# A gathered and dense expert layer: head 1 scored earlier, dots of group 0 moved, dense picks in six groups, seven slots for the last V rows, final norms interleaved

## What was changed

Six things change together. Head 1's queries and scores for blocks 0 and 1 are computed between the mixes of the last blocks and copied into the ring that selection reads, with no trip through DRAM; head 1's other half is scored beside head 0's (`half_query`, `half_scores`), and a fourth slot holds query weights. VectorE's dots of group 0 stand between its norms, and not behind them. The 16 dense choices are made in groups 2 to 7, not 2 to 8, and `dense_weights` follows group 8, not 9; ScalarE's bundles stand at other tiles of the U stream. In the last 32 V rows the ring has seven slots, the four U slots among them. The last norms are split into `normalise2` and `finish` and interleaved, with the scaling on ScalarE.

```diff
@@ -287,10 +288,12 @@
         s_fin = sem("result_ready")
-        dense_in = {2: 3, 3: 3, 4: 2, 5: 2, 6: 2, 7: 2, 8: 2}
+        s_lr = sem("ln2_scale_ready")
+        s_nm = sem("ln2_normalised")
+        dense_in = {2: 3, 3: 3, 4: 3, 5: 3, 6: 2, 7: 2}
         dense_of, order, stage_at = {}, [], {}
...
@@ -298,28 +301,36 @@
                 for q in range(4):
-                    at_row = 10 + q if n == 1 else (4 * c_ + q) * TOPK // (4 * len(chosen))
+                    at_row = 4 + q if n == 1 else 2 * q if len(chosen) == 1 else (4 * c_ + q) * TOPK // (4 * len(chosen))
                     stage_at.setdefault(TOPK * n + at_row, []).append((len(order) + c_, which, q))
...
         load_at = {}
-        for j in range(len(order)):
-            r = TOPK + 6 if j == 0 else TOPK + 12 if j == 1 else reads_at[j - 2] + 5
+        for j in range(2, len(order)):
+            r = TOPK + 14 if j == 2 else reads_at[j - 2] + 5
             load_at.setdefault(r, []).append(j)
...
             return (n // 2, n % 2) if kind == "F" else (n // 2, 2 + n % 2)
-        def bundle_after(n):
-            return 20 * (n - 2) + 2
+        bundle_after = {2: 9, 3: 33, 4: 57, 5: 81, 6: 102, 7: 123}
+        TAIL = TOPK * (NF - LAG)
+        def v_slot(row):
+            if row < TAIL:
+                return v_ring[:, row % RV, :], s_v[row % RV], row // RV + 1
+            k = (row - TAIL) % (RU + RV)
+            return rings[:, D * k:D * (k + 1)], s_vt[k], (row - TAIL) // (RU + RV) + 1
         def u_bank(i):
-            return bank[(4, 5, 2, 3, 0, 1, 6, 7)[i % 8]]
-        LAST_DENSE = 9
+            return bank[(i + 4) % 8]
+        LAST_DENSE = 8
         WT = 256
...
@@ -429,19 +440,21 @@
             sp.dma_start(skeys[0], keys_t[0]).then_inc(s_sk[0], 16)
+            sp.wait_ge(s_job, n_first + 6)
+            sp.dma_start(wq[1], wq_tiles[1]).then_inc(s_wq[1], 16)
             sp.wait_ge(s_wop, NB)
-            sp.dma_start(wq[1], wq_tiles[1]).then_inc(s_wq[1], 16)
             sp.dma_start(wq[2], wq_tiles[2]).then_inc(s_wq[2], 16)
+            sp.dma_start(wq[3], wq_tiles[3]).then_inc(s_wq[3], 16)
             sp.wait_ge(s_job, len(jobs))
             sp.dma_start(skeys[1], keys_t[1]).then_inc(s_sk[1], 16)
-            for h in range(3, HEADS):
+            for h in range(4, HEADS):
                 sp.wait_ge(s_qp, h)
-                sp.dma_start(wq[h % 3], wq_tiles[h]).then_inc(s_wq[h % 3], 16)
+                sp.dma_start(wq[h % 4], wq_tiles[h]).then_inc(s_wq[h % 4], 16)
             for i in range(2 * NKEYS):
...
                 elif i < RS:
-                    sp.wait_ge(s_qp, 2 + HEADS)
+                    sp.wait_ge(s_qp, 3 + HEADS)
                 else:
...
@@ -501,18 +514,31 @@
                 if row == RV - 1:
-                    pool.wait_ge(s_sc, 3)
+                    pool.wait_ge(s_sc, 4)
                     pool.nop(nofuse=True)
-                if row >= RV:
+                k = row - TAIL
+                if 0 <= k < RU:
+                    pool.wait_ge(s_dot, TOPK * NF - RU + k + 1)
+                    pool.nop(nofuse=True)
+                elif 0 <= k < RU + RV:
+                    pool.wait_ge(s_vu, max(r for r in range(TAIL) if r % RV == k - RU) + 1)
+                    pool.nop(nofuse=True)
+                elif k >= 0:
+                    pool.wait_ge(s_vu, row - RU - RV + 1)
+                    pool.nop(nofuse=True)
+                elif row >= RV:
                     pool.wait_ge(s_vu, row - RV + 1)
                     pool.nop(nofuse=True)
-                gather(v_ring[:, row % RV, :], peer_v, idx[:, n % 4, s:s + 1], s_v[row % RV])
+                slot_, landed, _ = v_slot(row)
+                gather(slot_, peer_v, idx[:, n % 4, s:s + 1], landed)
             def load_scores(j):
                 h, b = scores_of_choice(order[j])
-                pool.wait_ge(s_scp[h % 2], 16 * (h // 2 + 1))
-                if j >= 2:
-                    pool.wait_ge(s_scr, 2 + j - 1)
+                if h < 2:
+                    pool.wait_ge(s_scp[0], 32)
+                else:
+                    pool.wait_ge(s_scp[h % 2], 16 * (h // 2 + 2 * (1 - h % 2)))
+                pool.wait_ge(s_scr, 2 + j - 1)
                 pool.dma_start(sc_ring[:, j % 2].rearrange("p a n -> p (a n)"), sc_d[h, b]).then_inc(s_scl[j % 2], 16)
...
@@ -701,17 +727,26 @@
                 act.wait_ge(s_sc, 3 + h)
-                if h >= 2:
-                    act.wait_ge(s_scp[h % 2], 16 * (h // 2))
-                if h == 0:
-                    copy(stage[0][:, 2:4, :], pb[:, 0:512].rearrange("p (b n) -> p b n", b=2)).then_inc(s_sce, 1)
-                    act.wait_ge(s_sce, 1)
-                    act.dma_start(sc_d[0, 2:4].rearrange("b p n -> p b n"), stage[0][:, 2:4, :]).then_inc(s_scp[0], 16)
-                else:
-                    ps = pb if h % 2 == 0 else pd
-                    copy(stage[h % 2].rearrange("p b n -> p (b n)"), ps[:, :]).then_inc(s_sce, 1)
-                    act.wait_ge(s_sce, h + 1)
-                    act.dma_start(sc_d[h].rearrange("b p n -> p b n"), stage[h % 2]).then_inc(s_scp[h % 2], 16)
+                if h != 3:
+                    act.wait_ge(s_scp[h % 2], 16 * (h // 2 + 1 - 2 * (h % 2)))
+                ps = pd if h % 2 == 0 else pb
+                copy(stage[h % 2].rearrange("p b n -> p (b n)"), ps[:, :]).then_inc(s_sce, 1)
+                act.wait_ge(s_sce, h)
+                act.dma_start(sc_d[h].rearrange("b p n -> p b n"), stage[h % 2]).then_inc(s_scp[h % 2], 16)
+            def dense_scores_copy():
+                act.wait_ge(s_sc, 4)
+                copy(stage[0].rearrange("p b n -> p (b n)"), pb[:, :]).then_inc(s_sce, 1)
+                act.wait_ge(s_sce, 1)
+                for h in range(2):
+                    act.dma_start(sc_d[h, 2:4].rearrange("b p n -> p b n"),
+                                  stage[0][:, 2 * h:2 * h + 2, :]).then_inc(s_scp[0], 16)
+            def half_query(n, ps, dst):
+                act.wait_ge(s_qp, n)
+                copy(dst, ps[:, :].rearrange("p (a t) -> p a t", a=2)[:, :, 0:DT]).then_inc(s_qe, 1)
             ln_root(1)
...
@@ -723,30 +758,33 @@
             ln_root(3)
+            act.wait_ge(s_sc, 2)
+            half_query(3, pc, qT0[:, :, 0:DT])
             turned(2)
+            act.wait_ge(s_sc, 3)
+            copy(sc_ring[:, :, :, :].rearrange("p s a n -> p (s a n)"), bank[6]).then_inc(s_f23, 1)
             ln_root(4)
             turned(3)
-            act.wait_ge(s_qp, 3)
-            copy(qT0[:, :, DT:SEQ], pc[:, :].rearrange("p (a t) -> p a t", a=2)[:, :, 0:DT]).then_inc(s_qe, 1)
+            half_query(4, pc, qT0[:, :, DT:SEQ])
             mod_rows(range(6, 8))
...
             act.dma_start(gate2_d, gate2).then_inc(s_g2p, 16)
-            query_copy(1)
-            scores_copy(0)
-            for h in range(2, HEADS):
+            half_query(5, pa, qTs[1][:, :, DT:SEQ])
+            dense_scores_copy()
+            query_copy(2)
+            bundle(0)
+            for h in range(3, HEADS):
                 query_copy(h)
                 scores_copy(h - 1)
-                if h == 3:
-                    bundle(0)
                 if h == 5:
...
             scores_copy(HEADS - 1)
-            act.wait_ge(s_scp[0], 16 * HEADS // 2)
-            act.wait_ge(s_scp[1], 16 * HEADS // 2)
+            act.wait_ge(s_scp[0], 16 * (HEADS // 2 + 1))
+            act.wait_ge(s_scp[1], 16 * (HEADS // 2 - 1))
             for i in range(NKEYS):
                 for n in range(2, LAST_DENSE):
-                    if bundle_after(n) == i:
+                    if bundle_after[n] == i:
                         bundle(n)
...
@@ -773,7 +811,11 @@
             for b in range(NB):
-                ln_root(NB + b + 1)
+                act.wait_ge(s_lv, NB + b + 1)
+                nc.scalar.activation(stds[:, b % 2:b % 2 + 1], mvs[:, b % 2, 1:2], ACT.Sqrt).then_inc(s_ls, 1)
+                act.wait_ge(s_lr, b + 1)
+                nc.scalar.activation(ln2t[b % 2], ln2t[b % 2], ACT.Identity, bias=shifts[:, b % 2:b % 2 + 1],
+                                     scale=rstds[:, b % 2:b % 2 + 1]).then_inc(s_nm, 1)
         @block.vector
...
@@ -987,7 +1029,10 @@
                 if q == 0:
-                    dve.wait_ge(s_scl[j % 2], 16 * (j // 2 + 1))
+                    if j < 2:
+                        dve.wait_ge(s_f23, 1)
+                    else:
+                        dve.wait_ge(s_scl[j % 2], 16 * (j // 2))
                     top16(scores[:, 0, :], best[:, 0, :], besti[:, 0, :], rest[:, 0, :])
...
@@ -1032,9 +1077,9 @@
             def weigh(n, s):
-                row = TOPK * n + s
-                dve.wait_ge(s_v[row % RV], 16 * (row // RV + 1))
-                y, v, coef = yf[:, n % 2, :], v_ring[:, row % RV, :], expof[:, n % 4, s:s + 1]
+                v, landed, times = v_slot(TOPK * n + s)
+                dve.wait_ge(landed, 16 * times)
+                y, coef = yf[:, n % 2, :], expof[:, n % 4, s:s + 1]
```

(134 more changed lines are left out.)

## The computation

```python
x  = _layernorm(alpha * x + (1.0 + gate1) * y_mix, ln1_g, ln1_b)
h2 = x * (1.0 + scale2) + shift2
y_ffn = _peer(h2, peer_wq, peer_subkeys, peer_u, peer_v)
x  = _layernorm(alpha * x + (1.0 + gate2) * y_ffn, ln2_g, ln2_b)

def _peer(h, ...):                       # 8 heads, 2 x 128 keys, 16384 experts, top 16
    q = (t @ peer_wq).reshape(ntok, 8, 2, 128)
    s = jnp.einsum('thpd,hpnd->thpn', q, peer_subkeys)
    s1, i1 = lax.top_k(s[:, :, 0], 16)
    s2, i2 = lax.top_k(s[:, :, 1], 16)
    cand = s1[..., :, None] + s2[..., None, :]          # 16 x 16 per token and head
    top, pos = lax.top_k(cand, 16)
    idx = take(i1 * 128 + i2, pos)
    gate = softmax(top)
    a = gelu(einsum('thkd,td->thk', peer_u[idx], t))
    return einsum('thk,thkd->td', gate * a, peer_v[idx])
```

## Where the time went without the edit

| what | before |
|---|---|
| median of 3 runs | 1658.55 us (1649.33 to 1660.18) |
| profiled execution, time | 1653.49 us |
| profiled execution, span | 1651.5 us |
| PE busy | 1397.3 us (85%) |
| DVE busy | 1213.4 us (73%) |
| ACT busy | 271.9 us (16%) |
| POOL busy | 661.3 us (40%) |
| DMA, software queue | 274.50 MB, 75744 packets |
| DMA, main hardware queue | 194.65 MB, 59334 packets |
| mean granted TensorE clock | 0.933 |

### Profiler output for the unedited kernel

One profiled execution on the slowest core, in us unless ns is written; L12 is line 12 of the kernel. 1 busy time (PEld: TensorE's weight loads), 2 busy tenths in 40 slices (PEclk: granted clock), 3 DMA queues, 4 the chain that ended last, 5 costly groups with the idle time before them and its releaser, 6 DMA issues.

```text
span 1651.5 us, 16290 instructions
## 1 busy us (share of the span) xinstructions
PE 1397.3 (85%) x5067; PEld 910.8 (55%) x5067; DVE 1213.4 (73%) x2476; ACT 271.9 (16%) x614; POOL 661.3 (40%) x580
## 2 busy tenths in 40 slices
PE   2999999899985979899899913778999988999940
PEld 2474767455565868788788803665444433444410
DVE  4731554465798888998999899998777767766458
ACT  2313101002202020211111014883000000000000
POOL 1005000043864444445545464003556565665340
PEclk8999999999997989999999956999999998999975
DMA  9945011278897989999999986004999999999971
GB/s 342 398 153 178 26 38 52 89 259 292 263 390 263 362 314 376 376 381 386 370 379 384 378 325 233 1 1 177 405 408 407 409 408 409 409 406 408 333 245 64
DMA packets 139276, 474.65 MB, mean 287 GB/s; under 512 B 15051, under 2 KB 31221, under 8 KB 135093
## 3 DMA queue, kind: packets, MB, share of 16 engines
q0 software_dynamic: 75744, 274.50, 44.8%
q1 hardware_dynamic: 59334, 194.65, 30.8%
q10 hardware_dynamic: 4112, 4.46, 0.8%
HBM read 464.90 MB, written 8.65 MB: 287 GB/s over the span
## 4 chain that ended last, share of the span: by engine, by line
DVE 50%; DMA 21%; PE 16%; issue 7%; DVEq 3%; POOL 2%; ACT 0%; POOLq 0%
DMA rings<-in_peer_v,idx 17%; DVE yf L1041 13%; DVE rings L1020 12%; PE pa L1190 6%; DVE temps L1067 4%; PE pb L1314 2%; DVE big L1078 2%; DMA rings<-in_peer_u,idx 2%; DVE temps L932 2%; PE pb L1190 2%; DVE temps L936 2%; DVE temps L930 2%; DVE temps L933 2%; POOL rings L488 1%; DVE temps L938 1%
## 5 line engine op out<-in xcount | busy, mean ns | idle before, releaser
L488 POOL DMA_INDIRECT rings<-in_peer_v,idx x256 | 302.4, 1181 | 524.4 <-DVE yf L1041 483.5
L1041 DVE SCALAR_TENSOR_TENSOR yf<-rings,temps,yf 128x1024 f32<-128x1024 f32 x254 | 325.7, 1282 | 99.7 <-DMA rings<-in_peer_v,idx 99.4
L488 POOL DMA_INDIRECT rings<-in_peer_u,idx x256 | 286.9, 1121 | 278.1 <-DVE idx L970 117.9
L1020 DVE CUSTOM_DVE_ANT_0 rings<-rings,h2f 128x1024 f32<-128x1024 f32 x256 | 321.4, 1258 | 99.4 <-DMA rings<-in_peer_u,idx 78.1
L1449 PE MATMUL pb<-hT 128*128 128x256 f32 x512 | 120.4, 396 | 33.8 <-ACT big L755 33.8
L1477 PE MATMUL pa<-rings,big 128*128 128x512 f32 x256 | 122.3, 600 | 14.7 <-DMA rings<-in_peer_v 13.9
L1449 PEld LDWEIGHTS pb<-hT 128*128 128x128 f32 x512 | 102.0, 200 | 50.1 <-issue 34.9
L1449 PE MATMUL pd<-hT 128*128 128x256 f32 x512 | 116.1, 386 | 13.0 <-ACT big L755 13.0
L1477 PE MATMUL pb<-rings,big 128*128 128x512 f32 x256 | 120.4, 593 | 0.0
L1477 PE MATMUL pa<-hT,big 128*128 128x512 f32 x256 | 120.3, 592 | 0.0
L1477 PE MATMUL pb<-hT,big 128*128 128x512 f32 x256 | 120.3, 592 | 0.0
(11 more groups left out here) (206 smaller groups left out, 1673.0 us busy)
## 6 DMA issues: line engine op xcount, KB each, us to landing
rings<-in_peer_ut SPq DMA_DIRECT2D x64, 512.0 KB, 6.7
hT<-in_peer_ut SPq DMA_DIRECT2D x64, 512.0 KB, 6.9
rings<-in_peer_v SPq DMA_DIRECT2D x64, 512.0 KB, 6.8
hT<-in_peer_v SPq DMA_DIRECT2D x64, 512.0 KB, 6.8
big<-in_w_mod SPq DMA_DIRECT2D x24, 1024.0 KB, 9.9
big<-in_w_in SPq DMA_DIRECT2D x12, 1024.0 KB, 5.8
big<-in_wq_tiles SPq DMA_DIRECT2D x8, 1024.0 KB, 6.9
big<-in_w_out SPq DMA_DIRECT2D x1, 4096.0 KB, 16.4
```

The source lines that it names most:

```text
L488: pool.indirect_dma_start(ring, None, table[:, :], bass.IndirectOffsetOnAxis(ap=idx_col, axis=0)).then_inc(landed, 16)
L1020: nc.vector.tensor_tensor_reduce(out=u, in0=u, in1=h2f[:, n % 2, :], scale=1.0, scalar=0.0, op0=ALU.mult, op1=ALU.add, accum_out=dots[:, n ...
L1041: nc.vector.scalar_tensor_tensor(out=y, in0=v, scalar=coef, in1=y, op0=ALU.mult, op1=ALU.add).then_inc(s_vu, 1)
```

## Measured

Run time went down by 3.8%.

| what | after |
|---|---|
| median of 4 runs | 1591.72 us (1589.58 to 1597.28) |
| before, in the same comparison | 1655.8 us (1649.33 to 1660.18) |
| ratio to before | 0.9621, 95% interval 0.9578 to 0.9665 |
| profiled execution, time and span | 1597.28 us, 1595.4 us |
| busy: PE, DVE, ACT, POOL | 1387.8, 1213.6, 281.0, 664.0 us |

What follows compares the result with a forecast made beforehand. VectorE was taken to pace up to the weighting and full DMA engines the last stage: weighting ends near 1063 us, plus 502 us to the last weighing, plus about 29 us of norms, span 1594, about 1600 us measured, between 1572 and 1636.

Steps and rivals of the forecast that it cites:

- a sum of 1594: Whole kernel: the last weighing at 1565 us plus about 29 us of norms gives a span of 1594 us.
- The norms: After the last weighing: 36 falls to about 29 us, one norm done ahead, the others no longer waiting for each root.
- The weighting starts earlier: Start of the dense half's weighting: near 942 us from 1014, by 52 us of schedule and 20 us at the front.
- The reason given for the front: Front: 7 to 9 us waits for single group 0 U rows, some 50 us, filled by dots between norms; 20 us counted.
- Most of the earlier start is given back: Last stage: most of the 52 us returns, as 32 more rows make 201 MB, 492 us at 408 GB/s, against 451 us.
- The last stage: Weighting's end to last weighing: DMA engines full for 492 us plus 10 us, 502 us, from 1063 to 1565 us.
- The seven slots: Near the end: three V slots left the DMA at 327 GB/s; seven keep it fuller, so only 10 us is added.
- The way it could have ended slower: Dots waiting for gathers delay norms, queries and U stream; extra rows cost 2.1 us each, 67 us; 1672 us in all.

## Review

### Why the prediction was right, and the steps in it that were not

The forecast was 1600 us, between 1572 and 1636; the kernel takes 1591.72 us, 0.9621 of before (0.9578 to 0.9665). The profiled span came out at 1595.4 us against a sum of 1594. That closeness is luck: two misses of some 15 us cancel, as shown below, and the profiled execution is the slowest of four, the others having spans of 1588 to 1591 us.

**The main cause.** Two things make the time, and they are about equal. First, the front: VectorE gets to group 2 at 384.5 us instead of 416.6, and with the old front put back the kernel took 1624.88 us, 33 us more. It needs both of its parts: with only the dots moved, in the kernel before, the time was 1654.44 us against 1655.33, and with only the dots put back, in the kernel after, 1624.32 us. Second, the seven slots for the last 32 V rows: with three slots put back and nothing else, 1624.42 us, also 33 us more. The new dense schedule, the most visible move in the trace, is worth nothing: put back in the kernel after, the time was 1591.78 us, and made alone in the kernel before, 1654.55 us against 1655.33.

The 33 us are differences of medians, and the intervals leave each open by some 9 us either way (an estimate from the intervals of the ratios). The traces price the parts lower, and there they add up. The front is 26 us at the last dot (1533.1 with the old front, 1507.2 after). The slots are 25 us in the last rows (83 us with three, 58 with seven). The schedule, made in the kernel before, is 1 us (last dot 7 us later, last rows 8 us shorter). The norms are 3 us (below). That is 55 of the 56 us between the two profiled spans. Single executions differ by a few microseconds, so that each part is open by as much; undone in the kernel after, the schedule comes out at 6 us the other way in the traces, and at nothing by the medians. The norms had no run of their own.

**The weighting starts earlier: the group right, the front too small.** The start of the weighting of the dense half was put at 942 us from 1014, one group (52 us) and 20 us at the front. It came at 930.9 us. The group was worth 51.0 us, right; the front 32, not 20. The weighting was also taken as 121 us long, from a reading of its end before at 1135 us; it ended there at 1130.8 us and takes 117 us in both kernels.

**The reason given for the front: wrong.** The prediction read waits of 7 to 9 us for single U rows of group 0, some 50 us in all, and had them won back by dots of group 0 that stand between the norms instead of behind them. These were transfer times on the chain of waits. VectorE's own waits for U rows of group 0 were 2.4 us at most, the longest, 9.4 us, was in group 1, and all of them up to group 2 sum to 32.4 us. What the moved dots fill is another wait. VectorE's waits in the kernel before, from 260 us to the first dot of group 2 (waited for: us in total, times, longest):

```profile
DVE rings L1020 <- DMA rings<-in_peer_u,idx: 32.4, 14, 9.4
DVE rings L915 <- PE pa L1314: 16.9, 1, 16.9
DVE rings L915 <- PE pb L1314: 14.0, 2, 9.8
```

The lower two are the norms of blocks 1 to 3, for which TensorE has to finish the mixing layer: 30.9 us. In the kernel after the dots stand there and that wait is gone; U rows are waited for 24.4 us, 8 less, and ScalarE 6.8 us, 6 more. Together that is the 32 us of the front, within one. With the dots moved alone VectorE's waits for TensorE were gone too, but those for U rows rose to 62.7 us: the shorter path of head 1's scores is needed to keep the gain. GpSimd's timeline of the kernel before shows why:

```profile
369.36 0.94 POOL L488 DMA_INDIRECT rings<-in_peer_u,idx  x1 [0.30 <-issue]
379.50 0.59 POOL L516 DMA_DIRECT2D temps<-scores_d  x1 [9.20 <-DMA scores_d<-big]
380.39 0.98 POOL L488 DMA_INDIRECT rings<-in_peer_u,idx  x1 [0.31 <-issue]
```

GpSimd stood 9.2 us until head 1's scores had been stored, and issued no U gather. The load goes out at 379.5 us here and at 381.2 us with the dots moved alone, so earlier dots just lengthened the stand, to 38.3 us. In the changed kernel group 2 needs no load at that place, and the stand is gone. The trace agrees with the Trainium skill, "PSUM — Partial Sum Buffer", section "Engine vs sequencer instructions", by which the queues of ScalarE, VectorE and GpSimd are strictly first in, first out: one wait in GpSimd's stream held back gathers that were ready.

**Most of the earlier start is given back: right, and still too little.** The forecast let 41 of the 52 us return, as 32 more rows at 408 GB/s. In fact a group behind the weighting costs 65.7 us (460 us for seven) against 51 in front of it, and the gain of the schedule at the last dot is negative: made alone in the kernel before, it moved the last dot from 1527.0 to 1534.4 us. What saves it from being a loss is that the V stream then ends 54 us earlier and leaves the last rows to themselves, 78 us instead of 86.

**The last stage: too short by 16 us.** From the end of the weighting to the last weighing 502 us were forecast and 518 measured. The term took the DMA engines as full for 492 us and added 10. They are full up to the last dot (397 GB/s), and then move 297 GB/s for 58 us. In those rows VectorE also does 5.3 us of block 0's norm, which the term left out, and the last group of 16 rows is weighed every 1.38 us with no wait before it, so that VectorE sets the pace there. The weighting's end was 15 us earlier than forecast, this stage 16 us longer, and so the sum came out within 2 us.

**The seven slots: right in direction, under-priced.** They were counted as 18 us (28 us behind the full-rate time before, 10 after); put back alone they cost 33 by the medians and 25 in the last rows of the trace. With three slots the DMA engines moved 206 GB/s at a share of 0.64 with no stream beside them, a gather taking 5.1 us from issue to landing (median of 31). A slot is refilled only after its weighing. Of the 83 us 5.3 are block 0's norm, so a row takes 2.4 us and a slot comes round every 7.3 us, and the 5.1 us of the gather and the 1.3 us of the weighing are 6.4 of them: the round trip sets the pace (an estimate from these rows). With seven slots a row takes 58 / 32 = 1.8 us. The Trainium skill, "DMA: Bandwidth & Descriptors", section "Anatomy of one DMA — SWDGE (gpsimd) path", gives such a transfer a fixed 2.0 us and its bytes at 436 GB/s. For 0.52 MB that is an estimate of 3.2 us; the trace has 5.1 with up to three in flight, and the measurement decides. How much of it is fixed, and how much comes of gathers in flight together, no run here tells apart.

**The norms: right for their own stretch, over-counted for the whole.** From the last weighing to the end 36 to 29 us were forecast, and 36.8 to 29.2 measured. VectorE's timeline of the kernel after, at the first root behind the last weighing and the product after it:

```profile
1573.84 0.16 DVE L1142 RECIPROCAL temps<-temps 128x1 f32<-128x1 f32 x1 [0.27 <-ACT temps L815]
1574.08 0.21 DVE L1144 TENSOR_SCALAR temps<-temps 128x1 f32<-128x1 f32 x1
1574.38 1.23 DVE L1130 TENSOR_TENSOR big<-pa,big 128x1024 f32<-128x1024 f32 x1
```

The prediction had the others no longer wait for each root; the root is still waited for, 0.27 us as before. The stretch is shorter by the first part of block 0's norm, 5.3 us, done before the last 16 rows, and by the scaling of 128x1024, 0.81 us on VectorE before, which ScalarE now does beside it (1.24 us). But the 5.3 us are not saved, they are moved: with three slots and no stream beside them, the last rows took 78 us with the old norms and 83 with the new, in two kernels that otherwise differ only in the front. From the last dot to the end that is 114.7 against 112.1 us, a net 3 us. With seven slots it was not measured.

**The way it could have ended slower: only a trace of it.** Dots waiting for gathers were to delay the norms and the queries and lead to 1672 us, a figure that the prediction does not add up. The norm of block 3 did wait 6.2 us for its root, but because ScalarE was late with it, and the U stream began at 450.6 us against 452.6. ScalarE held that stream up for 47 us before and no longer does; it ends at 892 us instead of 952, and nothing gains by it, as the weighting waits for VectorE at 931.

### What to carry to other kernels

Price a move of work across a boundary by what the work costs on the other side: a group (without the dense picks in it) cost 51 us where VectorE set the pace and 66 us where the DMA engines did, and starting the second stage 51 us earlier was worth nothing. Where an engine waits for a DMA, look at the queue that issues it, and at what stands in front of the issue; a wait there cannot be won by moving the consumer, and two changes that are each worth nothing, here within 1 us, can be worth 33 us together (24 us in the traces). A transfer time on a chain of waits is not a wait of the engine behind it; add up the engine's own waits, by what ended them, before you price them. Look for buffers that fall free in the last stage: four idle slots lent to the last 32 rows were about half of the gain.

### What the runs showed of the hardware

Gathers of 0.52 MB with three slots to land in leave the DMA engines at 206 GB/s, though nothing else uses them; seven slots bring 297 GB/s, and 397 to 410 GB/s are seen where a second stream runs beside the gathers. Which of these is worth having depends on the consumer: at 297 GB/s VectorE was nearly the limit. Starting the V stream 54 us earlier left its own length alone (455 to 457 us in every kernel here, TensorE being busy for 443 us of it in the kernel after), while the groups beside it took 65 to 66 us each in all of them.
